# Differential attention of the sample group in chunks of 512 keys, two loads each

## The chip, the cores and the metric

The kernel runs on one core of a Trainium2 chip. The metric is the device time in microseconds (us) of the whole program. PE is the matrix engine (PEld its weight loads), DVE the vector engine, ACT the scalar engine, POOL the general one, SP the engine that only issues transfers. L12 is line 12 of the kernel before.

## The reference, cut to what matters

One step of a hybrid decoder layer for a prompt (1024 tokens) and a sample group (8 sequences of 4 new tokens, each with 4096 cached keys in pages). The changed part is the sample's differential attention over its cache:

```
k_all = concatenate([gather_pages(cache_k, page_table), kb])     # (8, 4096+4, 4 heads, 2, 64)
v_all = concatenate([gather_pages(cache_v, page_table), vb])     # (8, 4096+4, 4 heads, 128)
logits = einsum('bqhcd,bkhcd->bhcqk', q, k_all) * 64 ** -0.5 + bias
p = softmax(where(causal, logits, -inf))
o = einsum('bhqk,bkhe->bqhe', p[:, :, 0] - lam * p[:, :, 1], v_all)
```

The same stage does the sample's selective attention (an indexer scores all keys, the top 256 are kept by a mask) and the prompt's selective attention.

## The kernel before, in words

The stage that matters is `selective_and_sample_stage`, from about 598 to 1345 us. Two streams of steps run in it side by side on the same engines: the sample's walk (`Walk`, `sample_attention`) and the prompt's selective attention (`prompt_selective`). `beside` fixes their order: 366 steps of the walk and 128 of the prompt are merged so that both are through by the same share at any time. Every engine goes through its part of the merged list in order.

The prompt's steps are L (logits), E (exponentials), T (turned probabilities), V (values) for each of 8 blocks of queries and 4 head pairs; a block of index i has (i+1)*128 keys, so the steps grow.

The walk first scores the indexer (steps "i", "I"). Then come 34 chunks of kind B (differential attention: two groups g of four sequences, 16 chunks of 256 keys and one of the new keys each) and 18 of kind A (selective: 8 chunks of 512 keys and one of new keys in each group). For a chunk n of kind B the steps are:

- k (L1628, `turn_keys`): for each of four sequences j, PE turns the gathered keys by 8 transposes (L1648) into two PSUM banks; ACT copies each bank (128x512, L1767) to `kt`.
- s (L1651, `logits`): PE, 32 instructions of 256 columns for a chunk (L1668) to one PSUM bank; DVE then takes the maximum, ACT the exponentials (L1777), and a rescale factor.
- p (L1703): PE turns the probabilities (L1710), ACT copies them.
- o (L1713, `outputs`): PE multiplies with the gathered values (L1731), DVE adds to the sum (L1905).

The order is k(n+1) for j = 0, 1, 2, p(n), k(n+1) for j = 3, o(n), s(n+1). A chunk of new keys needs no turned keys. After each group, step "f" brings the group's result to the tokens (L1759).

Gathers are indirect DMAs on POOL's queue (L1526). A B unit of 256 keys needs 4 gathers of keys and 4 of values, 512 KB each; each of the eight slots of `kv` holds one unit. Keys of the next unit are gathered when the slot has been turned (`t_full`), its values when the outputs that read the slots are done (`pv_done`):

```python
elif j == 0:
    eng.wait_ge(pv_done, walk.units[walk.before(u)] + 1)
unit(u, 1, j)
```

A units take half a slot each, so two are in flight. On DVE the sample's top-k is cut into 67 slices; one is run after each "s" and "o" (`topk_slice`). The 66th makes the cut that SP moves (L1575), the 67th the mask (L1841 to L1849), which the first A chunk needs.

Of the kernel before, what the change touches and what calls it, by code (L numbers as in the profile page):

```python
# [21 lines left out]
P = 128  # L22
# [1379 lines left out]
class Walk:  # L1402
# [11 lines left out]
    def __init__(self):  # L1414
        self.chunks = []
        for kind, n_units in (("B", NCB), ("A", NCA)):
            for g in range(2):
                self.chunks += [(kind, g, c) for c in range(n_units)] + [(kind, g, -1)]
# [13 lines left out]
        self.units = [n for n, (kind, g, c) in enumerate(self.chunks) if c >= 0]  # L1432
        self.first_a = sum(self.chunks[n][0] == "B" for n in self.units)
# [8 lines left out]

    def first(self, n):
        return n == 0 or self.new(n - 1)

    def width(self, n):
        return NS if self.new(n) else P * RKB if self.chunks[n][0] == "B" else CH

    def unit(self, n):

        return sum(m < n for m in self.units)
# [5 lines left out]
    def before(self, u):  # L1457

        return u - 2 if u > self.first_a else u - 1

# [8 lines left out]
    def fills(self, step):  # L1469
# [3 lines left out]
        if step[0] == "k" and not self.new(step[1]):  # L1473
            return [step + (x,) for x in range(2 if self.chunks[step[1]][0] == "B" else 1)]
# [3 lines left out]
def sample_attention(nc, io, M, K, S):  # L1478
# [12 lines left out]
    kt = M.X[:, 4:8, :]  # L1491
    prob = S.sb("prob", [P, 2, CH])
# [23 lines left out]
    loaded = M.gathered  # L1516
    (t_full, t_read, i_done, relu_done, sc_mm, sc_done, w_mm, w_ready, s_done, st_done, d_done, p_ready, a_ready,
# [6 lines left out]
    def pool(eng):  # L1524
# [5 lines left out]
        def unit(u, v, j):  # L1530
            kind, g, c = chunks[walk.units[u]]
            if kind == "B":
                gather(4 * v + j, 0, 1024, kv_rows[kind, v], M.gather_b, (4 * g + j) * NCB + c)
# [3 lines left out]
        def keys(u):  # L1537
            for j in range(4):
                if u == 0:
                    eng.wait_ge(t_full, fill["i", NCI - 1, 0, 1, j] + 1)  # L1540
                else:
                    n = walk.units[walk.before(u)]
                    eng.wait_ge(t_full, fill["k", n, j, 1 if chunks[n][0] == "B" else 0] + 1)
                unit(u, 0, j)

        def values(u):
            for j in range(4):
                if u == 0:
                    eng.wait_ge(t_full, fill["i", NCI - 1, 1, 1, j] + 1)
                elif j == 0:  # L1550
                    eng.wait_ge(pv_done, walk.units[walk.before(u)] + 1)
                unit(u, 1, j)
# [24 lines left out]
    def pe(eng):  # L1577
# [53 lines left out]
        def turn_keys(n, j):  # L1631
# [3 lines left out]
            u = walk.unit(n)  # L1635
            eng.wait_ge(loaded[walk.half(u)][j], 16 * walk.arrivals(u))
            if kind == "A":
                t = bank(("k", n, j, 0))
# [5 lines left out]
            for x in range(2):  # L1644
                t = bank(("k", n, j, x))
# [6 lines left out]
        def logits(n):  # L1652
# [3 lines left out]
            if not walk.new(n):  # L1656
                eng.wait_ge(t_read, fill["k", n, 3, 1 if kind == "B" else 0] + 1)
            if n:
                eng.wait_ge(p_ready, n)
            if kind == "B":  # L1660
# [4 lines left out]
                else:  # L1665
                    for m in range(4):
                        for j in range(4):
                            last = nc.tensor.matmul(M.PS[32 * j:32 * j + 32, L0, 0:w], M.QBB[:, m, 4 * g + j, :],  # L1668
                                                    kt[:, j, m * w:(m + 1) * w], start=(m == 0), stop=(m == 3))
                if c == NCB - 1:  # L1670
                    for r in range(RKB):
                        last = nc.tensor.matmul(M.PS[:, L0, r * P + 64:(r + 1) * P], K("ident"),
# [40 lines left out]
        def outputs(n):  # L1713
            kind, g, c = chunks[n]
            w = walk.width(n)
            kw = 512 if kind == "B" else P
            if n:
# [1062 lines left out]
```

## Time and profile before

| | |
|---|---|
| median of 3 runs | 2798.57 us (2796.87 to 2798.85) |
| profiled execution | 2806.35 us |
| its span, first to last instruction | 2804.6 us |
| mean granted PE clock | 0.947 |
| PE busy | 2479.4 us, 88% |
| DVE, ACT, POOL busy | 38%, 23%, 18% |
| bytes moved by POOL's gathers (queue q0) | 176.19 MB |

Busy time is that of instructions; PE's idle time in a stretch is its length less PE's busy time. The granted clock is a share of 2.4 GHz; 0.5 is 1.2 GHz. In timelines, "idle before" names what ended the idle time of the engine just before a row.

### The profile page before, as it was taken

To read this page: it belongs to the slowest core of one execution; us is meant where nothing else is said; L and a number is where in the kernel's file an instruction comes from. 1 tells how busy PE (TensorE), PEld (TensorE's weight loads), DVE (VectorE), ACT (ScalarE), POOL (GpSimd) and SP (SyncE) were. 2 spreads that over 40 slices of the span, in tenths; PEclk is the share of its full clock that TensorE was granted. 3 is DMA by queue.
4 is the path that set the end of the run, shared out by engine and by line. 5 is a ranking of instruction groups with operands and counts; after the bars stand their busy time and mean duration, and the time that the engine had idled before them with its cause. 6 is when DMAs were issued, how large, how long until landed. Compare 5 with 4: busy or idle time off the path is not lost. (4 is left out here: it accounts for less than half of the span.)

```text
span 2804.6 us, 31636 instructions
## 1 busy us (share of the span) xinstructions
PE 2479.4 (88%) x12321; PEld 1544.8 (55%) x12321; DVE 1069.8 (38%) x2316; ACT 657.9 (23%) x1627; POOL 507.4 (18%) x622
## 2 busy tenths in 40 slices
PE   6999987867887887788697975989999999989999
PEld 4644435643554554456343452456666666668888
DVE  4479988831665666434121140311212112110000
ACT  2321114544543544344010141111101101100000
POOL 1120221122664555564000100000000000000000
PEclk9999998977998999899898998999999999999999
DMA  4212000034997988564302003021111111021100
GB/s 127 69 58 69 27 5 34 1 121 140 338 338 250 326 297 278 150 169 133 137 1 102 3 1 135 16 56 38 38 38 38 35 34 38 23 92 55 55 16 14
DMA packets 145343, 273.03 MB, mean 97 GB/s; under 512 B 13905, under 2 KB 81674, under 8 KB 145162
## 3 DMA queue, kind: packets, MB, share of 16 engines
q0 software_dynamic: 49408, 176.19, 18.5%
q1 hardware_dynamic: 94588, 90.50, 9.9%
q10 hardware_dynamic: 1200, 4.33, 0.4%
q8 instruction: 100, 1.64, 0.2%
q14 instruction: 47, 0.39, 0.0%
HBM read 257.23 MB, written 13.61 MB: 97 GB/s over the span
## 5 line engine op out<-in xcount | busy, mean ns | idle before, releaser
L595 PE MATMUL PS<-X,XT 128*128 128x512 f32 (+5 forms) x864 | 331.9, 540 | 4.4 <-DMA X<-w_in 4.4
L2548 PE MATMUL PS<-XT,ffn_wg 128*128 128x352 f32 x1056 | 323.4, 464 | 0.9 <-DMA ffn_wg<-w_gate 0.9
L2558 PE MATMUL PS<-XT,ffn_wu 128*128 128x352 f32 x1056 | 316.0, 459 | 0.0
L2558 PEld LDWEIGHTS PS<-XT,ffn_wu 128*128 128x128 f32 x1056 | 200.7, 190 | 111.7
L2548 PEld LDWEIGHTS PS<-XT,ffn_wg 128*128 128x128 f32 x1056 | 198.7, 191 | 109.8 <-issue 6.6
L595 PEld LDWEIGHTS PS<-X,XT 128*128 128x128 f32 (+1 forms) x864 | 155.3, 184 | 167.1 <-issue 140.7
L1767 ACT COPY X<-PS 128x512 f32<-128x512 f32 x352 | 193.8, 592 | 217.3 <-PE PS L1648 132.5
L839 DVE TENSOR_SCALAR_CACHE_REDUCE mask<-score,cand 128x384 bf16<-128x384 f32 (+2 forms) x198 | 181.5, 942 | 3.2
L1648 PE MATMUL PS<-ident_f,XT 128*128 128x128 f32 x1024 | 148.0, 290 | 35.3 <-ACT X L1767 31.0
L2037 PE MATMUL PS<-dn_w,H 128*128 128x256 f32 x704 | 155.6, 383 | 8.6 <-DMA dn_w<-w_down 8.6
L1648 PEld LDWEIGHTS PS<-ident_f,XT 128*128 128x128 f32 x1024 | 119.7, 148 | 63.6 <-issue 57.3
L2037 PE MATMUL PS<-XT,H 128*128 128x256 f32 x704 | 153.3, 380 | 0.0
L2037 PEld LDWEIGHTS PS<-dn_w,H 128*128 128x128 f32 x704 | 134.9, 192 | 29.2 <-DMA dn_w<-w_down 9.1
L1526 POOL DMA_INDIRECT XT<-cache_b_k,gather_b x128 | 120.1, 939 | 155.2 <-PE PS L1648 122.3
L2037 PEld LDWEIGHTS PS<-XT,H 128*128 128x128 f32 x704 | 133.4, 190 | 19.6 <-DVE X L2062 0.8
L2601 DVE TENSOR_SCALAR ffn_gc<-ffn_gb,cols 128x1072 f32<-128x1072 f32 x22 | 18.4, 838 | 329.6 <-ACT ffn_gb L2579 329.6
L1526 POOL DMA_INDIRECT XT<-cache_b_v,gather_b x128 | 120.0, 938 | 79.5 <-PE PS L1731 49.4
L2062 DVE TENSOR_TENSOR X<-PS,X 128x256 f32<-128x256 f32 (+1 forms) x36 | 15.2, 423 | 309.5 <-PE PS L2037 309.0
L1731 PE MATMUL PS<-XT,sa_pt 128*32 128x512 f32 (+1 forms) x1024 | 87.9, 476 | 23.0 <-DMA XT<-cache_b_v,gather_b 18.8
L2223 DVE TENSOR_TENSOR X<-PS,X 128x512 f32<-128x512 f32 (+1 forms) x36 | 24.8, 688 | 146.6 <-PE PS L2155 146.6
L1332 DVE TENSOR_REDUCE sa_a_negmax<-PS 128x1 f32<-128x128 f32 (+7 forms) x64 | 45.8, 753 | 79.6 <-PE PS L1016 79.1
L1905 DVE SCALAR_TENSOR_TENSOR sa_oacc<-sa_oacc,sa_alpha,PS 128x512 f32<-128x512 f32 (+1 forms) x48 | 29.5, 614 | 119.1 <-PE PS L1731 112.2
(370 smaller groups left out, 3294.5 us busy)
## 6 DMA issues: line engine op xcount, KB each, us to landing
ffn_wg<-w_gate SPq DMA_DIRECT2D x22, 512.0 KB, 3.7
ffn_wu<-w_up SPq DMA_DIRECT2D x22, 512.0 KB, 3.6
X<-w_in SPq DMA_DIRECT2D x4, 2048.0 KB, 7.9
XT<-w_down SPq DMA_DIRECT2D x2, 2816.0 KB, 13.9
X<-x_prompt ACTq DMA_DIRECT2D x8, 512.0 KB, 7.3
wo_w<-w_out SPq DMA_DIRECT2D x4, 1024.0 KB, 9.6
X<-x_prompt SPq DMA_DIRECT2D x8, 512.0 KB, 12.8
ms_keys<-cache_mem_k SPq DMA_DIRECT2D x8, 512.0 KB, 5.0
```

Source lines behind the costliest of these rows:

```text
L595: last = nc.tensor.matmul(M.PS[0:n, s % 3, 0:chunks[j].width], XT[:, c, t * P:t * P + n], w[:, j % 2, c, 0:chunks[j].width], start=(c == 0 ...
L839: self.link.send(nc.vector.tensor_scalar(self.mask[:, sc], self.score[:, sc], as_float[:, x:x + 1], 0.0, op, ALU.add, accum_out=self.count ...
L1332: nc.vector.tensor_reduce(negmax[:, e:e + 1], slot(e, 0, nk), axis=AX.X, op=ALU.max, negate=True).then_inc(max_done, 1)
L1526: nc.gpsimd.indirect_dma_start(kv[:, slot, half * 512:half * 512 + n], None, src, bass.IndirectOffsetOnAxis(ap=table[:, col:col + 1], axis ...
L1648: last = nc.tensor.transpose(t[:, q * P:(q + 1) * P], kv[:, j, r * 512 + m * P:r * 512 + (m + 1) * P], K("ident"))
L1731: last = nc.tensor.matmul(M.PS[32 * j:32 * j + 32, L1, 0:kw], pt[:, n % 2, q * P + 32 * j:q * P + 32 * j + 32], kv[:, 4 + j, r * kw:(r + 1 ...
L1767: nc.scalar.copy(dst, M.PS[0:dst.shape[0], T0 + x % 2, 0:dst.shape[1]]).then_inc(t_read, 1)
L1905: nc.vector.scalar_tensor_tensor(oacc[:, 0:kw], oacc[:, 0:kw], alpha[:, x], M.PS[:, L1, 0:kw], ALU.mult, ALU.add).then_inc(o_done, 1)
L2037: last = nc.tensor.matmul(M.PS[:, s % 4, 0:ncol], lhs(c, t), w[q % 2][:, c, :], start=(c == 0), stop=(c == kc - 1))
L2223: nc.vector.tensor_tensor(x, M.PS[0:n, s % 4, :], x, ALU.add).then_inc(added, 1)
L2548: last = nc.tensor.matmul(M.PS[:, G0 + x, 0:TW], wg[:, f % 2, c, :], XT[:, c, x * TW:(x + 1) * TW], start=(c == 0), stop=(c == KC - 1))
L2558: last = nc.tensor.matmul(M.PS[:, U0 + x, 0:TW], wu[:, f % 2, c, :], XT[:, c, x * TW:(x + 1) * TW], start=(c == 0), stop=(c == KC - 1))
```

## The change

Chunks of kind B have 512 keys (8 a group) and are fetched as two loads of 256: steps k and o carry a load v. The turned keys of both loads of a chunk are kept at once (`kt`, the unused half of `rel` and a new tile `kt_more`); one s and one p serve both loads; the outputs of both add up in one PSUM bank. The walk has 334 steps. The order of a chunk is k(n+1, load 0) for j = 0, 1, 2, p(n), k(n+1, load 0) for j = 3, o(n, load 0), k(n+1, load 1) for all j, o(n, load 1), s(n+1). Each gather is issued at the walk's step whose completion frees its slot. DVE runs a top-k slice after steps p and the first o too. Values of load 1 go to the slots that the outputs of load 0 read.

```diff
@@ Walk.__init__
-        for kind, n_units in (("B", NCB), ("A", NCA)):
+        for kind, n_chunks in (("B", NCB // 2), ("A", NCA)):
@@
-        self.steps += [("k", 0, j) for j in range(4)] + [("s", 0)]
+        self.steps += self.turns(0, 0) + self.turns(0, 1) + [("s", 0)]
         for n in range(end + 1):
-            keys = [("k", n + 1, j) for j in range(1 if self.new(n + 1) else 4)] if n < end else []
-            self.steps += keys[:3] + [("p", n)] + keys[3:] + [("o", n)]
+            keys = self.turns(n + 1, 0)
+            self.steps += keys[:3] + [("p", n)] + keys[3:] + [("o", n, 0)] + self.turns(n + 1, 1)
+            if self.loads(n) == 2:
+                self.steps.append(("o", n, 1))
             if n < end:
                 self.steps.append(("s", n + 1))
@@
+    def loads(self, n):
+        return 0 if self.new(n) else 2 if self.chunks[n][0] == "B" else 1
+
+    def following(self, u):
+        return [x for x in range(u + 1, min(u + 3, len(self.units))) if self.before(x) == u]
@@ sample_attention
+    kt_more = S.sb("kt_more", [P, 2, 1024])
@@
+    def pair_of_heads(j, x):
+        if x == 0:
+            flat = kt[:, j, :]
+        elif j < 2:
+            flat = rel[:, 1, 1024 * j:1024 * j + 1024]
+        else:
+            flat = kt_more[:, j - 2, :]
+        return flat.rearrange("p (m n) -> p m n", m=2)
@@ pool
-        for u in range(len(walk.units)):
-            keys(u)
-            if u:
-                values(u - 1)
-        values(len(walk.units) - 1)
+        for v in range(2):
+            for j in range(4):
+                eng.wait_ge(t_full, fill["i", NCI - 1, v, 1, j] + 1)
+                unit(0, v, j)
+        for step in steps:
+            if step[0] == "k" and not walk.new(step[1]):
+                u, j = walk.units.index(step[1:3]), step[3]
+                eng.wait_ge(t_full, fill[walk.fills(step)[-1]] + 1)
+                for x in walk.following(u):
+                    unit(x, 0, j)
+            elif step[0] == "o" and not walk.new(step[1]):
+                eng.wait_ge(pv_done, walk.outs[step[1:]])
+                for x in walk.following(walk.units.index(step[1:])):
+                    for j in range(4):
+                        unit(x, 1, j)
@@ pe, outputs(n, v)
+            blocks = [(2 * v + r, r) for r in range(RKB)] if kind == "B" else [(q, 4 * walk.half(u) + q) for q in range(4)]
+            for q, r in blocks:
                 for j in range(4):
                     last = nc.tensor.matmul(M.PS[32 * j:32 * j + 32, L1, 0:kw],
                                             pt[:, n % 2, q * P + 32 * j:q * P + 32 * j + 32],
-                                            kv[:, 4 + j, r * kw:(r + 1) * kw], start=(q == 0), stop=(q == w // P - 1))
+                                            kv[:, 4 + j, r * kw:(r + 1) * kw], start=(q == 0), stop=(q == 3))
@@ act
-                    j, x = key[2:]
-                    turned(key, kt[:, j, x * CH:(x + 1) * CH])
+                    v, j, x = key[2:]
+                    if chunks[n][0] == "B":
+                        o = v * P * RKB
+                        turned(key, pair_of_heads(j, x)[:, :, o:o + P * RKB])
@@ dve
+            elif step[0] == "p" or step[0] == "o" and step[2] < walk.loads(step[1]) - 1:
+                topk_slice(1)
```

## Rows read from the trace of the kernel before

**Rows 1.** Stretches: us, busy PE, PEld, DVE, ACT, POOL, PEclk, DMA share, GB/s.
```profile
694.10:881.80 187.70, 153.22 (x1386) 96.54 (x1386) 118.87 (x228) 87.54 (x226) 108.66 (x116) 0.94 0.93 334
881.80:915.90 34.10, 28.87 (x169) 18.38 (x169) 14.61 (x28) 11.84 (x29) 10.30 (x11) 0.71 0.47 149
915.90:1119.00 203.10, 171.71 (x1595) 110.21 (x1598) 129.09 (x233) 95.56 (x233) 113.78 (x121) 0.95 0.87 305
1119.00:1158.30 39.30, 27.05 (x144) 14.32 (x144) 20.32 (x33) 8.57 (x22) 16.48 (x17) 0.73 0.41 115
1158.30:1331.30 173.00, 150.95 (x1469) 103.28 (x1469) 71.77 (x158) 83.68 (x189) 101.71 (x105) 0.94 0.57 161
```

**Rows 2.** PE timeline, end of the first group: start, length, [idle before].
```profile
870.02 1.92 PE L1731 MATMUL PS<-XT,sa_pt 128*32 128x512 f32 x16 [0.56 <-DMA XT<-cache_b_v,gather_b]
...
881.83 3.64 PE L1731 MATMUL PS<-XT,sa_pt 128*32 128x512 f32 x16 [4.73 <-DMA XT<-cache_b_v,gather_b]
```

**Rows 3.** POOL timeline, gathers of values between those outputs.
```profile
872.24 0.94 POOL L1526 DMA_INDIRECT XT<-cache_b_v,gather_b  x1 [1.57 <-PE PS L1731]
...
875.97 0.93 POOL L1526 DMA_INDIRECT XT<-cache_b_v,gather_b  x1 [0.30 <-issue]
```

**Rows 4.** Landing times, gathers issued at 872 to 877 and 900 to 905.
```profile
DMA to landing us min/median/max: 5.7/5.7/5.7
...
DMA to landing us min/median/max: 5.1/5.2/5.3
```

**Rows 5.** PE timeline, one chunk of differential attention.
```profile
941.79 1.92 PE L1731 MATMUL PS<-XT,sa_pt 128*32 128x512 f32 x16
943.53 1.91 PE L1668 MATMUL PS<-X,QBB 128*32 128x256 f32 x32
...
950.18 1.06 PE L1648 MATMUL PS<-ident_f,XT 128*128 128x128 f32 x8 [1.12 <-ACT X L1767]
951.64 0.41 PE L1710 MATMUL PS<-ident_f,sa_prob 128*128 128x128 f32 x2 [0.40 <-ACT X L1767]
...
954.14 1.92 PE L1731 MATMUL PS<-XT,sa_pt 128*32 128x512 f32 x16
```

**Rows 6.** PE timeline, logits of 512 keys in the selective part.
```profile
1189.74 1.04 PE L1680 MATMUL PS<-X,QBA 128*32 128x512 f32 x8
```

**Rows 7.** ACT groups by form, 900 to 1110 and 1158 to 1331.
```profile
L1777 ACT ACTIVATE sa_prob<-PS,sa_nmax 128x256 f32<-128x256 f32 x15 | 7.2, 479 | 7.1 <-DVE sa_nmax L1887 7.1
...
L1777 ACT ACTIVATE sa_prob<-PS,sa_nmax 128x512 f32<-128x512 f32 x15 | 10.4, 691 | 7.0 <-DVE sa_nmax L1887 6.9
```

**Rows 8.** PE timeline, steps L and T of the prompt's sixth block.
```profile
1093.68 1.56 PE L1273 MATMUL PS<-KTA,QTA 64*128 64x512 f32 x8
...
1096.79 1.93 PE L1668 MATMUL PS<-X,QBB 128*32 128x256 f32 x32
...
1105.72 1.47 PE L1285 MATMUL PS<-ident_f,X 128*128 128x128 f32 x12
```

**Rows 9.** DVE and PE timeline, where the sample's mask is made.
```profile
1130.83 0.35 DVE L1841 TENSOR_SCALAR sa_work<-sa_cand,sa_cut 128x256 f32<-128x256 f32 x1 [4.57 <-DMA sa_cut<-sa_cut_t]
...
1137.77 0.71 DVE L1849 TENSOR_SCALAR sa_mask<-sa_work 128x1056 bf16<-128x1056 f32 x1
...
1141.28 2.82 PE L1285 MATMUL PS<-ident_f,X 128*128 128x128 f32 x12 [10.73 <-DVE X L1341]
```

**Rows 10.** POOL and PE timelines, first differential chunk.
```profile
677.61 0.94 POOL L1526 DMA_INDIRECT XT<-cache_b_k,gather_b  x1 [25.77 <-PE PS L1648]
...
683.02 0.94 POOL L1526 DMA_INDIRECT XT<-cache_b_k,gather_b  x1 [0.46 <-PE PS L1648]
...
694.10 3.64 PE L1731 MATMUL PS<-XT,sa_pt 128*32 128x512 f32 x16 [2.96 <-DMA XT<-cache_b_v,gather_b]
```

**Rows 11.** PE timeline, two more waits.
```profile
746.11 1.93 PE L1731 MATMUL PS<-XT,sa_pt 128*32 128x512 f32 x16 [2.54 <-DMA XT<-cache_b_v,gather_b]
...
905.81 1.92 PE L1759 MATMUL PS<-X,const 128*32 128x512 f32 x2 [4.29 <-DVE X L1913]
```

More of the change, by code:

```diff
@@ L1415, in __init__ @@
         self.chunks = []
-        for kind, n_units in (("B", NCB), ("A", NCA)):
+        for kind, n_chunks in (("B", NCB // 2), ("A", NCA)):
             for g in range(2):
-                self.chunks += [(kind, g, c) for c in range(n_units)] + [(kind, g, -1)]
+                self.chunks += [(kind, g, c) for c in range(n_chunks)] + [(kind, g, -1)]
         self.steps = []
@@ L1431, in __init__ @@
         self.news = [n for n in range(end + 1) if self.new(n)]
-        self.units = [n for n, (kind, g, c) in enumerate(self.chunks) if c >= 0]
-        self.first_a = sum(self.chunks[n][0] == "B" for n in self.units)
+        self.units = [(n, v) for n in range(end + 1) for v in range(self.loads(n))]
+        self.first_a = sum(self.chunks[n][0] == "B" for n, v in self.units)
+        self.outs = {step[1:]: x + 1 for x, step in enumerate(s for s in self.steps if s[0] == "o")}
         self.fill, x = {}, 0
@@ L1441, in new, with turns @@
         return self.chunks[n][2] < 0
+    def loads(self, n):
+        return 0 if self.new(n) else 2 if self.chunks[n][0] == "B" else 1
+    def turns(self, n, v):
+        if n == len(self.chunks) or v and self.loads(n) < 2:
+            return []
+        return [("k", n, v, j) for j in range(1 if self.new(n) else 4)]
     def first(self, n):
@@ L1446, in width @@
     def width(self, n):
-        return NS if self.new(n) else P * RKB if self.chunks[n][0] == "B" else CH
-    def unit(self, n):
-        return sum(m < n for m in self.units)
+        return NS if self.new(n) else CH
     def half(self, u):
@@ L1473, in fills @@
         if step[0] == "k" and not self.new(step[1]):
-            return [step + (x,) for x in range(2 if self.chunks[step[1]][0] == "B" else 1)]
+            return [step + (x,) for x in range(self.loads(step[1]))]
         return [step] if step[0] == "p" else []
@@ L1530, in unit @@
         def unit(u, v, j):
-            kind, g, c = chunks[walk.units[u]]
+            n, half = walk.units[u]
+            kind, g, c = chunks[n]
             if kind == "B":
-                gather(4 * v + j, 0, 1024, kv_rows[kind, v], M.gather_b, (4 * g + j) * NCB + c)
+                gather(4 * v + j, 0, 1024, kv_rows[kind, v], M.gather_b, (4 * g + j) * NCB + 2 * c + half)
             else:
                 gather(4 * v + j, walk.half(u), 512, kv_rows[kind, v], M.gather_a, (4 * g + j) * NCA + c)
[L1537 to L1552, printed above, removed]
         for h in range(NCI):
@@ L1656, in logits @@
             if not walk.new(n):
-                eng.wait_ge(t_read, fill["k", n, 3, 1 if kind == "B" else 0] + 1)
+                eng.wait_ge(t_read, fill[walk.fills(walk.turns(n, walk.loads(n) - 1)[-1])[-1]] + 1)
             if n:
@@ L1711, in turn_probabilities, with outputs @@
                 last.then_inc(t_full, 1)
-        def outputs(n):
+        def outputs(n, v):
             kind, g, c = chunks[n]
-            w = walk.width(n)
             kw = 512 if kind == "B" else P
-            if n:
-                eng.wait_ge(o_done, n)
-            if n and walk.first(n):
-                eng.wait_ge(mixed, walk.news.index(n - 1) + 1)
-            eng.wait_ge(t_read, fill["p", n] + 1)
+            if v == 0:
+                if n:
+                    eng.wait_ge(o_done, n)
+                if n and walk.first(n):
+                    eng.wait_ge(mixed, walk.news.index(n - 1) + 1)
+                eng.wait_ge(t_read, fill["p", n] + 1)
             if walk.new(n):
@@ L1753, in pe @@
             elif step[0] == "o":
-                outputs(step[1])
+                outputs(*step[1:])
             else:
@@ L1800, in act @@
                 for key in walk.fills(step):
-                    j, x = key[2:]
-                    turned(key, kt[:, j, x * CH:(x + 1) * CH])
-                if n and step[2] == 0:
+                    v, j, x = key[2:]
+                    if chunks[n][0] == "B":
+                        o = v * P * RKB
+                        turned(key, pair_of_heads(j, x)[:, :, o:o + P * RKB])
+                    else:
+                        turned(key, kt[:, j, 0:CH])
+                if n and step[2:] == (0, 0):
                     exps(n - 1)
```

29 lines of the change are left out of this document (16 added, 13 removed).

## The prediction

> **What bounds the kernel now.** I read the page first: PE is busy for 88% of the span and its slices never fall below seven tenths for long, so whatever lengthens PE's path in the changed stage lengthens the kernel. Then I cut the stage of the sample's attention at its outputs [rows 1]. The two groups of differential attention take 187.7 and 203.1 us, PE idle for 34.5 and 31.4 us of them, the gathers at 334 and 305 GB/s. Both groups have 16 chunks of 256 keys. The first group, where the prompt's blocks are small, does 12.5 us a chunk, the second 13.5.
>
> The timelines show what ends the wait of each chunk. There is one place for a chunk's values. POOL can only issue the four gathers of the next values once the outputs that read the last ones are done; then they are issued 1.24 us apart and land 5.1 to 5.7 us after issue [rows 3, 4]. From the start of one output (870.02) to the earliest start of the next (881.83) this is 1.9 of output, 0.3, 3.7 of issue, 5.7 of landing: 11.6 to 11.8 us, and there PE waits 4.73 us for it [rows 2]. I call this the value loop. It is a floor under every load of values, whatever PE does. The other floor is PE's own chain [rows 5]: output 1.74, logits 1.85, four steps of turned keys at about 1.4, turned probabilities 0.5, one wait of 1.1 in which ACT does the exponentials, together 10.2 us without the prompt's steps (9.3 where those fill the waits). With some 2.4 prompt steps a chunk it is at or over the value loop. So at present both floors lie close together in every chunk, and neither wastes the other.
>
> **What changes, part by part.** The number of loads of values stays 32, and each still waits for the outputs before it, so the value loop stays at 11.8 us per load. Gathers, turns and copies of keys stay in number and size too (two copies of 128x512 for each of four slots and load). What changes is how PE's work is spread between outputs.
>
> *Saved per 512 keys.* One exponential of 512 (0.69) for two of 256 (2 x 0.48) [rows 7], with it one read of its sum and one rescale on ACT; on PE one wait of 1.12 [rows 5] instead of two, so about 0.9 us. Logits: a group of eight instructions of 512 columns takes 1.04 us with its lead [rows 6], thirty-two in a row about 3.55, against 2 x 1.85 [rows 5]. Nothing on DMA.
>
> *Spread.* Between the outputs of a chunk's first and second load (the short half) PE has output 1.75 and four steps of keys, 7.2 us, plus two prompt steps. Between the second and the next chunk's first (the long half) it has output 1.75, logits 3.55, four steps 4.2 to 5.6, probabilities 0.65 (four for two), waits 0.7 to 1.5: 12.0 us plus 2.6 prompt steps. The short half is below the value loop and is held at 11.8; its slack cannot be given to the long half, which is above it. A pair was 2 x 12.5 in the first group. It becomes 11.8 + 12.0 + prompt steps of the long half. The bytes do not decide: a pair moves 8.4 MB, at 334 GB/s [rows 1] 25.1 us, below that sum for nearly every pair.
>
> *First group.* Eight short halves and the long half ahead of the last chunk, which turns no keys, run at the value loop: 9 x 11.8 = 106. Six long halves: 6 x 12.0 = 72, their prompt steps 10.7 (worked out by the spreading rule, blocks 1 to 3, sized by the matmuls of each step), 2 of waits for ACT. Together 191 against 187.7: +3.
>
> *Second group.* 106 + 72 + 19.4 of prompt steps (blocks 4 and 5) + 5 of waits = 202.6 against 203.1: 0.
>
> *Start.* The keys of the second load can only be gathered as those of the first are turned, issues 677.6 to 683.0 [rows 10]. They land at 683.2 to 688.6, are turned by 689.7, the logits end at 693.8, and turns, probabilities and prompt steps bring the first output to about 702.6 instead of 694.1. The wait of 2.96 for values there goes, since these are now issued before the second keys. +8.
>
> *Between the groups.* Four more steps of keys (5.8) and longer logits (1.7) before the first output of the second group, 0.9 of prompt steps; the wait of 4.29 for DVE [rows 11] now lies behind these: +4.
>
> *Mask of the sample.* DVE runs the top-k in slices, one after each step s and o. Before, the mask's slice starts in the step after the last output, waits until 1130.83 for the cut to be moved and ends at 1138.5; step T of the prompt waits 10.73 us for it [rows 9]. The output itself ended near 1122.6. With slices at the steps p and o as well, the count puts the cut two slices earlier, and its transfer lies under the two last value loops; the 7.6 us of mask start right after the last output. The wait shrinks to about 4.5: -6.
>
> *Selective part.* The 128 prompt steps are spread over 334 sample steps instead of 366. When differential attention ends 80 have been issued instead of 84, so a whole L, E, T, V of the sixth block moves into the part where PE is busy for 151 of 173 us [rows 1]. L is 3.1 (1093.68 to 1096.79), T 1.47, V as T [rows 8]; with a wait, +7.
>
> *Clock.* An output after an idle of 2.96 or 4.73 us ran at 1.2 GHz, 3.64 us for 1.92 [rows 2, 10]; after 2.54 it ran at 2.4 GHz [rows 11]. Short halves idle for 11.8 - 7.2 - their prompt steps, over 2.9 us in about nine of fifteen. Nine times 1.7 is 15 us, on the path because the long half follows. The groups now lose about 21 us to the half clock (granted 0.94 and 0.95 [rows 1]), and I let 6 of it go, as its waits fall into the slack: +9.
>
> *Unknown costs.* The copy of turned keys now writes two pieces of 256. No row shows it; I take nothing, as the elements are the same. From above it can cost no more than splitting did for the exponentials, 0.27 each, 8 in each of 12 long halves, 26 us. A landing at 5.1 instead of 5.7 takes 0.6 from eighteen value loops, 11 us.
>
> **Sum:** 3 + 0 + 8 + 4 - 6 + 7 + 9 = +25 to +26. The profiled execution took 2806.35 us (span 2804.6); its span becomes about 2831. The median of the runs is 2798.57, 8 below that execution, and the change carries over: 2825. This case alone reaches from +8 to +45.
>
> **Rivals.**
> *Values land early (faster).* The value loop decides only if a gather needs its 5.1 to 5.7 us. If those are queueing behind key gathers, fewer at a time will land sooner. Against it: those at 900 had little ahead of them and took 5.1 [rows 4]. If a landing fell to 3.3, eighteen loops would save 2.4 each, 43 us, and the clock's 9 would go: 26 - 52 = -26, 2773. It ends on the faster side from a landing of about 4.2 down. The Trainium skill (DMA: Bandwidth & Descriptors, the anatomy of one DMA on the gpsimd path) puts a transfer at 2.0 us plus its bytes over 436 GB/s; for 512 KB that is 3.2 us, and the sum by it would be this rival's. The trace does not agree, with 5.1 at the least in rows 4. Chance 0.17.
>
> *The waits vanish into the slack (no change).* PE's 66 us of idle in the two groups are mostly waits for ACT and DVE behind the prompt's exponentials. If those in the long halves, some 40% or 26 us, move into the short halves, where slack hides them, the sum is 0: 2799. For it: ACT has less to do. Against it: DVE and ACT get the prompt's work in the same order. Chance 0.14.
>
> *The clock falls in every short half (slower still).* If all fifteen fall and the spell outlasts the output into the logits, each costs about 3 us, 45 instead of 9: +62, 2861; with half the copies' bound it is the same size. Chance 0.09.
>
> The forecast itself has 0.60. A measurement of this kernel can tell about 0.2%, 5.6 us, from no change. Slower: 0.60 + 0.09; same 0.14; faster 0.17. The range from 2788 to 2850 leaves out the outer part of the first and last rival.
>
> **What would show it.** In the profile after: outputs (instruction PS<-XT,sa_pt) in pairs, 11.6 to 12 us apart within a chunk and 13 to 18 between chunks; a wait for the DMA of cache_b_v ahead of almost every second output, 2 to 4 us; outputs of 3.6 us behind several; landing still 5 to 6 us; first output near 702; the wait for the mask near 4.5; the selective part some 7 us longer. If the short halves measure under 10.5 us or no wait for values shows, the prediction falls.

## The result and the profile after

The changed kernel is slower. Six executions of each: 2831.5 us after (2825.8 to 2836.1) and 2797.7 us before (2792.4 to 2798.9), ratio 1.0123 with an interval of 1.0107 to 1.0138, about +34 us. The prediction said 2825, between 2788 and 2850, slower. The profiled execution took 2826.95 us (span 2825.0), 20.6 above the profiled one of before.

The first view is the stage cut into stretches at its outputs, as in [rows 1]: the start, the first group, the way to the second, the second group, the way to the gated branch (what the prediction calls the selective part), and that branch. Columns: stretch, its us, busy PE, PEld, DVE, ACT, POOL with their instruction counts, granted TensorE clock, DMA share, GB/s.

```profile
598.00:700.80 102.80, 71.70 (x472) 38.30 (x472) 11.38 (x31) 49.68 (x81) 33.07 (x35) 0.82 0.53 182
700.80:906.80 206.00, 151.93 (x1083) 81.66 (x1086) 103.82 (x179) 78.01 (x185) 105.90 (x113) 0.87 0.83 292
906.80:942.10 35.30, 29.27 (x209) 18.15 (x209) 21.85 (x39) 16.40 (x38) 14.44 (x15) 0.94 0.62 210
942.10:1148.60 206.50, 160.86 (x1250) 94.64 (x1249) 109.92 (x183) 83.56 (x185) 110.11 (x117) 0.92 0.83 291
1148.60:1182.00 33.40, 29.31 (x152) 15.79 (x156) 18.39 (x29) 8.73 (x23) 16.09 (x16) 0.72 0.41 119
1181.80:1354.80 173.00, 153.29 (x1524) 103.44 (x1525) 75.99 (x167) 85.71 (x196) 101.48 (x105) 0.97 0.57 161
```

Most of the loss stands in one row. The first group went from 187.7 to 206.0 us, while PE had less to do in it (151.9 us busy for 153.2) and ran at 0.87 of its clock instead of 0.94. The first output came at 700.78 instead of 694.10, the second group takes 3.4 more, and the way to the gated branch 6.2 less. The last output of the branch moved from 1331.3 to 1354.8, +23.5.

What PE waits for, between the first differential output and the last, before and after. Columns: waiting line and releaser, us in total, times, longest.

```profile
PE PS L1648 <- ACT X L1767: 30.0, 46, 2.5
PE PS L1731 <- DMA XT<-cache_b_v,gather_b: 18.8, 9, 4.8
PE PS L1710 <- ACT X L1767: 9.5, 21, 1.7
```

```profile
PE PS L1752 <- DMA XT<-cache_b_v,gather_b: 59.0, 16, 10.1
PE PS L1667 <- ACT X L1791: 24.6, 52, 2.2
PE PS L1730 <- ACT X L1791: 4.5, 8, 1.5
```

The two views are cut at different ends: the one after leaves out the wait of 7.88 us ahead of the last output, the one before takes in the 2.96 us ahead of its first. Counted alike, PE waits 66.8 us for values, in 17 waits, where it waited 15.9 in 8. The wait rose by 51 us and comes in every chunk of 512 ahead of its second output, and once more ahead of the last chunk's first. The waits for ACT fell by about 10. The PE timeline of one chunk shows where (start, length, idle before and releaser in brackets). It answers to [rows 2, 5]:

```profile
838.92 1.93 PE L1752 MATMUL PS<-XT,sa_pt 128*32 128x512 f32 x16
840.78 1.09 PE L1667 MATMUL PS<-ident_f,XT 128*128 128x128 f32 x8
...
845.70 1.07 PE L1667 MATMUL PS<-ident_f,XT 128*128 128x128 f32 x8 [1.03 <-ACT X L1791]
846.60 0.82 PE L1285 MATMUL PS<-ident_f,X 128*128 128x128 f32 x6
851.50 3.64 PE L1752 MATMUL PS<-XT,sa_pt 128*32 128x512 f32 x16 [4.08 <-DMA XT<-cache_b_v,gather_b]
854.88 2.83 PE L1687 MATMUL PS<-X,QBB 128*32 128x512 f32 x16
...
859.35 1.09 PE L1667 MATMUL PS<-ident_f,XT 128*128 128x128 f32 x8
...
867.58 0.64 PE L1752 MATMUL PS<-XT,sa_pt 128*32 128x512 f32 x4
```

The short half, 838.92 to 851.50, is 12.6 us long with PE out of work from 847.4. The long half, to 867.58, is 16.1 with hardly a gap. It begins with an output at half clock, the first sixteen logits take 2.83 us instead of 1.92, and output and logits together take 7.85, to 859.35. At full clock that is 1.74 [rows 5] and 3.57 (below), 5.3. POOL's timeline and the landing of the gathers that it issues in this short half (answering to [rows 3, 4]; min, median, max):

```profile
841.15 0.94 POOL L1550 DMA_INDIRECT XT<-cache_b_v,gather_b  x1 [3.09 <-PE PS L1752]
...
844.88 0.94 POOL L1550 DMA_INDIRECT XT<-cache_b_v,gather_b  x1 [0.30 <-issue]
...
DMA to landing us min/median/max: 5.5/6.2/6.5
```

Over both groups the landing of values is 5.0/5.8/7.9 us (min, median, max of 124 gathers); before it was 5.1/5.7/7.8. The chain of output, four issues and a landing did not get shorter.

### The profile page after: what moved, and what is told of

It reads as the page before. It is cut to its first block and busy times, and to the rows that moved or that the text cites. A ratio compares the mean times of both kernels' runs of the same rounds, so it can differ in the third digit from the quotient of the medians.

```text
span 2825.0 us, 30382 instructions
## 1 busy us (share of the span) xinstructions
PE 2475.7 (88%) x11809; PEld 1518.8 (54%) x11809; DVE 1048.3 (37%) x2236; ACT 647.5 (23%) x1563; POOL 507.0 (18%) x622
## 5 line engine op out<-in xcount | busy, mean ns | idle before, releaser
L1791 ACT COPY X<-PS 128x512 f32<-128x512 f32 x224 | 129.6, 589 | 274.8 <-PE PS L1667 183.5
L1667 PE MATMUL PS<-ident_f,XT 128*128 128x128 f32 x1024 | 140.1, 279 | 32.7 <-ACT X L1791 26.0
L1752 PE MATMUL PS<-XT,sa_pt 128*32 128x512 f32 (+1 forms) x1024 | 100.0, 526 | 72.6 <-DMA XT<-cache_b_v,gather_b 66.8
L1667 PEld LDWEIGHTS PS<-ident_f,XT 128*128 128x128 f32 x1024 | 111.5, 141 | 69.7 <-issue 57.3
L2092 DVE TENSOR_TENSOR X<-PS,X 128x256 f32<-128x256 f32 (+1 forms) x36 | 15.2, 423 | 309.4 <-PE PS L2067 308.9
L1752 PEld LDWEIGHTS PS<-XT,sa_pt 128*32 128x32 f32 x1024 | 30.5, 119 | 109.4 <-issue 109.1
## 6 DMA issues: line engine op xcount, KB each, us to landing
X<-x_prompt SPq DMA_DIRECT2D x8, 512.0 KB, 11.6
```

The lines of the kernel that those rows point to most:

```text
L1667: last = nc.tensor.transpose(t[:, q * P:(q + 1) * P], kv[:, j, r * 512 + m * P:r * 512 + (m + 1) * P], K("ident"))
L1752: last = nc.tensor.matmul(M.PS[32 * j:32 * j + 32, L1, 0:kw], pt[:, n % 2, q * P + 32 * j:q * P + 32 * j + 32], kv[:, 4 + j, r * kw:(r + 1 ...
L1791: nc.scalar.copy(dst, src).then_inc(t_read, 1)
```

## The experiments

All times stand beside runs of the kernel before on the same chip: 2799.4 us for e1 to e4, 2797.3 for e5 and e7 to e9, 2800.5 for e6 and e10, 2799.8 for e11. "First, way, second, way, branch" are the stretches above.

**e1, a second place for half of the values.** The values of a chunk's second load go, for two of the four slots, into rows of `rel` that are free then; their gathers are issued without a wait for the first load's output.

```diff
-            if kind == "B":
+            if kind == "B" and v and half and j < 2:
+                col = (4 * g + j) * NCB + 2 * c + half
+                nc.gpsimd.indirect_dma_start(rel[:, 0, 1024 * j:1024 * j + 1024], None, kv_rows[kind, v], ...)
+            elif kind == "B":
```

> The changed kernel, with a second place for the values of the second load for two of the four sequences (the half of the relu buffer that is free by then), so that after the first outputs only two gathers stand between them and the second outputs, not four. Bytes, matmuls, copies and order of steps as in the changed kernel. Value loop: the short halves go from 12.1 us to 1.9 + 0.3 + 1.2 + 5.5 = 8.9 or to PE's own 8 to 10, say 9.5; sixteen of them save about 40 us, the outputs at half clock mostly go too (10 us), while DMA now limits a pair to about 25: together 25 to 45 us off the changed kernel, so 2786 to 2806, near or below the kernel before. Rival (the cost is PE's heavier chain in the long half and the copies in two pieces): at most 5 us off, 2826 or more. Rival (landing gets longer when more gathers are in flight, DMA is the bound): short halves shrink but long halves grow by as much, under 10 us off.

Measured: 2778.2 us (ratio 0.9928, 0.9911 to 0.9944), 53 us under the changed kernel. Its stretches (first group, second group, branch):

```profile
702.20:870.50 168.30, 137.57 (x1083) 79.77 (x1083) 104.07 (x179) 78.27 (x185) 105.86 (x113) 0.97 0.93 352
905.20:1088.80 183.60, 153.04 (x1249) 92.12 (x1248) 109.81 (x183) 83.65 (x185) 110.32 (x117) 0.97 0.89 323
1121.70:1298.00 176.30, 156.50 (x1521) 106.05 (x1521) 76.16 (x167) 86.06 (x196) 101.51 (x105) 0.95 0.55 158
```

Short halves are 8.6 to 10.9 us, three outputs of 32 are slow (3.6 us) instead of thirteen, the clock is 0.97 in both groups, and the same bytes move at 352 GB/s instead of 292. The landing is no shorter (4.8/6.3/7.7). So it was not bytes and not the landing that held the short halves, but that the gathers could not be issued earlier.

**e2, the logits ahead of the second output.** The step s of the next chunk moves from the long half into the short one: 3.6 us of PE's work into the slack.

```diff
-            if self.loads(n) == 2:
-                self.steps.append(("o", n, 1))
-            if n < end:
-                self.steps.append(("s", n + 1))
+            tail = [("o", n, 1)] if self.loads(n) == 2 else []
+            nxt = [("s", n + 1)] if n < end else []
+            self.steps += nxt + tail
```

> The changed kernel with one step moved: the logits of the next chunk stand ahead of the second outputs instead of behind them. Same gathers, same places. Value loop: PE's logits (3.6 us) fill the idle of the short half and leave the long one; a short half stays at 12 to 12.5, a long one falls from 15.4 to about 12.3. 12 long halves times 3 is 36, and fewer outputs at half clock, 8: 30 to 45 us off the changed kernel, 2786 to 2801, equal to the kernel before or a little faster. Rival (PE's work, not where it stands, is the cost): within 5 us of 2831.

Measured: 2816.5 us (ratio 1.0065, 1.0048 to 1.0082), 15 under the changed kernel. Both groups:

```profile
700.60:898.70 198.10, 147.39 (x1094) 83.33 (x1095) 108.88 (x189) 78.79 (x185) 105.94 (x113) 0.91 0.85 304
935.60:1140.80 205.20, 158.00 (x1264) 94.38 (x1266) 117.86 (x192) 83.74 (x185) 110.15 (x117) 0.95 0.83 293
```

That is half of the least that was expected. The first group gains 8 us, the second 1, the way to the branch 9 (24.6 us), and the way between the groups loses 2. The unequal halves cost something, but less than the shared place: the short halves, which now hold the logits, are 12.4 to 17.3 us and the long ones 11.6 to 16.1, so with the work made more even both stand at or above the floor of the value loop, and PE still waits 51.8 us for values, of 66.8.

**e3, PE kept warm.** Three matmuls whose result nothing reads (into a bank that the logits write over) are put ahead of the second output, where PE waits for values.

```diff
+            if v:
+                for x in range(3):
+                    nc.tensor.matmul(M.PS[:, L0, :], K("ident"), pt[:, n % 2, :], start=True, stop=True)
```

> The changed kernel with three matmuls of 512 columns (2.6 us) on probabilities, into a bank that is free there, ahead of the wait for the second load's values; their result is used by nothing. Clock theory: the second outputs run in 1.92 instead of 3.64 us in most of the eleven chunks where they were slow, and the logits behind them start fast: about 2.5 us each, 20 to 28 off, 2803 to 2811. If the idle itself is the cost and the clock is a side effect: within 5 us of 2831, or up to 3 slower where idle was under 2.6.

Measured: 2825.2 us (ratio 1.0095, 1.0078 to 1.0112). Both groups:

```profile
701.40:894.20 192.80, 158.36 (x1127) 87.42 (x1127) 103.88 (x179) 78.16 (x185) 105.88 (x113) 0.98 0.88 311
929.90:1135.30 205.40, 173.18 (x1297) 99.85 (x1297) 109.86 (x183) 83.47 (x185) 110.15 (x117) 0.97 0.84 292
```

The clock is 0.98 and 0.97, and four outputs are slow instead of thirteen. The first group is 13 us shorter, the second 1. In the first group the long halves lost 14.2 us and the short ones grew by 1.1, so the half clock explains 13 of its 18 us. In the second the long halves lost 5.9 us and the short ones grew by 4.9: mainly where PE's idle time was shorter than the added matmuls (1.8 and 1.4 us in three short halves), these stand on the path themselves. There e3 shows only that no more than 6 us are the clock's.

The stage ended 13 us earlier, but the median fell by 6, which is neither the 20 to 28 us of the clock theory nor within the 5 of its rival. The rest of the program took 11 us more in this profile than in that of the changed kernel (1481.6 us behind the stage, for 1470.2), in a part that the edit does not touch; in the eleven other profiles it took 1469.6 to 1477.9 us. How much of the 13 us the other executions kept is not shown.

**e4, the order of the gathers alone.** The kernel before, 256 keys a chunk, with its gathers issued in the order of the walk's k and o steps as the changed kernel does.

```diff
-        for u in range(len(walk.units)):
-            keys(u)
-            if u:
-                values(u - 1)
-        values(len(walk.units) - 1)
+        ...
+        for step in steps:
+            if step[0] == "k" and not walk.new(step[1]):
+                ...
+                for x in walk.following(walk.units.index(n)):
+                    unit(x, 0, j)
+            elif step[0] == "o" and not walk.new(step[1]):
+                eng.wait_ge(pv_done, n + 1)
+                ...
```

> The kernel before, with only the second part of the change: gathers issued as the walk's steps complete instead of keys of a unit, then values of the one before. Chunks of 256 keys stay. Theory: the first values are gathered at 652 to 657 instead of 684 to 689, so the wait of 2.96 and the slow output there go, some 3 to 5 us off 2798; everything later is issued in the same order, 0. Rival (the new order of gathers is what costs): 20 us or more above 2798.

Measured: 2792.5 us (ratio 0.9982, 0.9970 to 0.9993), first output at 690.4 instead of 694.1, groups of 187.9 and 202.2 us. The ratio makes it 5 us (2 to 8 by the interval), and those to the better: the loss is not in the order but in the chunks of 512 and what comes with them. Of that, e5 tries the prompt's pace; the top-k slices at the steps p and o were not tried alone in the changed kernel.

**e5, the prompt at its old pace.** The changed kernel with as many prompt steps beside the differential part as before, so that none is left over for the branch.

```diff
-        order = beside(walk.steps, a_steps, lambda step: 1.0, lambda step: 1.0)
+        order = beside(walk.steps, a_steps,
+                       lambda step: 2.0 if step[0] in "ps" and walk.loads(step[1]) == 2 else 1.0, lambda step: 1.0)
```

> The changed kernel with the prompt's steps spread as before: steps s and p of a chunk of two loads count double, so 84 of the 128 prompt steps are issued by the end of differential attention, not 80. Step of the prediction on trial: four steps moved into the selective part cost 7 us. If so, 4 to 9 us off the changed kernel there (its last output relative to its first 166 instead of 173), against 1 to 3 more in differential attention: 2825 to 2830. If PE's busy time decides nothing in the selective part: within 3 us of 2831.

Measured: 2846.4 us (ratio 1.0155, 1.0125 to 1.0185), 15 over the changed kernel, where 2825 to 2830 was expected. First group:

```profile
699.40:912.30 212.90, 153.02 (x1085) 83.23 (x1085) 106.56 (x185) 78.90 (x186) 105.97 (x113) 0.87 0.80 282
```

The second is 212.7 us long, the branch 171.9. Against the two profiles of the changed kernel (the second is e9, below) the prompt steps left beside the differential part cost 7 us in the first group, 4 to 6 in the second and 4 to 5 between them (39.8 us), and brought the branch 1 to 4. The long halves have no slack for them.

**e9, the changed kernel a second time**, with no edit, beside e5, e7 and e8, to see how much its stretches move.

> The changed kernel once more, for a second profile. Its first profile was 20 us over that of before while the runs differ by 34. If the difference is scatter of the clock from execution to execution, 2825 to 2836 again, with the second outputs slow in another number of chunks than 13 and the sixteen short halves at 12.1 again.

Measured: 2831.7 us (ratio 1.0106, 1.0077 to 1.0135). First output 702.4, then 206.3, 35.0, 208.4, 32.5 and 176.2; short halves of 11.8 to 14.0 us (mean 12.4), 14 slow outputs, end of the branch at 1360.8 instead of 1354.8. One stretch moves by up to 3 us between these two executions (and by 4.5 in e6, below). Over the changed kernel and its variants (e1, e2, e3, e7, e9) the branch is 172.5 to 176.4 us, mean 174.0; in the kernels with the old pace (before, e4, e5, e6, e8, e10, e11) it is 168.7 to 174.0, mean 172.3.

**e7, e1 and e2 together.** One buffer had to move with them: the scratch of the mask's scan is in `kt_more` instead of `rel`. It is used behind the second group, where e7 lost nothing.

> The changed kernel with both edits: two more places for values and the logits of the next chunk ahead of the second outputs. If what the logits' place won by itself (15 us) was only the filling of the value loop's idle, it wins nothing once that idle is gone: 2773 to 2783, as with the places alone. If it wins by itself (earlier exponentials, fewer waits for ACT), 10 to 15 us below 2778.

Measured: 2796.3 us (ratio 0.9989, 0.9973 to 1.0004), 18 slower than e1 alone, where 2773 to 2783 was expected. It has groups of 183.3 and 193.2 where e1 has 168.3 and 183.6. PE's waits, first of e1 and then of e7:

```profile
PE PS L1775 <- DMA XT<-cache_b_v,gather_b: 27.1, 12, 6.6
PE PS L1689 <- ACT X L1814: 24.9, 52, 2.2
...
PE PS L1689 <- DMA XT<-cache_b_k,gather_b: 2.4, 3, 1.2
...
PE PS L1709 <- ACT sa_kt_more L1814: 0.7, 1, 0.7
```

```profile
PE PS L1774 <- DMA XT<-cache_b_v,gather_b: 17.1, 4, 5.5
PE PS L1688 <- DMA XT<-cache_b_k,gather_b: 14.6, 9, 3.8
PE PS L1708 <- ACT sa_kt_more L1813: 9.2, 11, 1.9
```

Once the wait for values is off the path, moving the logits up takes work from between the last copy of turned keys and their use: the logits now stand right behind that copy and wait for it (9.2 for 0.7 us), and the turns of the next keys come to stand ahead of their landing (14.6 for 2.4). PE was also busy for 12 us more in the two groups (302 for 291 us), at a granted clock of 0.94 and 0.95 for 0.97; how the loss divides between the waits and this is not shown. The same edit gave 15 us while the values bound, and cost 18 once they did not.

**e8, chunks of 256 with two places.** e4 with a second place for all four slots' values in every other chunk.

```diff
+            if kind == "B" and v and u % 2:
+                nc.gpsimd.indirect_dma_start(rel[:, j // 2, 1024 * (j % 2):1024 * (j % 2) + 1024], None, ...)
```

> The kernel before (chunks of 256 keys, gathers in the walk's order) with two places for the values of every sequence (the relu buffer, free in differential attention). It asks whether the gain of the two more places needs the chunks of 512. Theory of the value loop: in the first group it is a floor here too (12.3 a chunk), the second group is mostly PE's chain (13.5). Without it the first group falls to PE's 11 to 11.8 or the transfers' 12.4 at 334 GB/s: 0 to 15 us off the run with gathers in order (2792), the second group 0 to 5: 2775 to 2792. Rival (chunks of 512 are themselves worth nothing, the places everything): as fast as the changed kernel with places, 2778 or less. Rival (chunks of 512 worth 0.9 us a pair on PE): 2785 to 2792.

Measured: 2773.6 us (ratio 0.9906, 0.9879 to 0.9933).

```profile
690.00:862.50 172.50, 148.59 (x1388) 93.48 (x1387) 117.17 (x226) 88.80 (x228) 110.12 (x117) 0.97 0.98 357
891.60:1089.80 198.20, 171.32 (x1594) 110.59 (x1595) 127.93 (x232) 95.76 (x233) 114.17 (x121) 0.96 0.89 308
1127.00:1295.80 168.80, 146.70 (x1473) 99.36 (x1476) 71.75 (x158) 83.35 (x189) 102.20 (x105) 0.97 0.59 165
```

PE waits for no values any more. The place alone gives about 20 us against e4 (the ratios are 0.9906 and 0.9982) and no chunk of 512 is needed for it. Beside e1 the groups are 4 and 15 us longer: there the chunks of 512 show what they save on PE (137.6 for 148.6 us busy, 153.0 for 171.3). But e1 starts 12 us later, takes 5 us more between the groups (34.7 for 29.1) and 7 more in the branch, less 4 on the way, and so the two end within 5 us of each other, about what their intervals allow. With a second place on both sides the 34 us between the kernels are gone. Chunks of 512 with a second place for all four slots, not two, were not tried.

**e6, the mask one slice earlier.** The kernel before with one slice more of the sample's top-k, at the step p of the last gathered chunk.

```diff
+            elif step[0] == "p" and step[1] == 32:
+                topk_slice(1)
```

> The kernel before (blocks of 256 keys, gathers in their old order) with one alteration: one more slice of the top-256 selection, on the p step of the last gathered block of the second group, so that the slice that writes the cut and the slice that writes the mask each come one slice earlier. Theory (the mask step of the prediction: in the kernel before, the main matmuls wait for a mask that VectorE writes behind a 4.57 us wait for the cut's DMA; one slice earlier that DMA is covered by the last gathered block's output): the wait of the matmul on line 1285 for VectorE, 10.73 us before, falls to under 3, the stretch from the last differential output to the first output of the gated branch from 39.4 us to 33, all other stretches stay, and the time falls by 6 to 7 us, ratio 0.9975. Rival 1 (the time is given back in the selective branch, since its first keys or probabilities are then late): the stretch shortens by 6, the branch lengthens by as much, ratio 1.000. Rival 2 (the mask's 7 us on VectorE only move ahead of the evictions that the prompt's matmuls wait for): the stretch stays at 37 to 39, ratio 1.000.

Measured: 2793.2 us (ratio 0.9973, 0.9963 to 0.9984), -7. DVE's timeline at the mask and PE's at the prompt's step T, which answer to [rows 9]:

```profile
1120.21 0.35 DVE L1841 TENSOR_SCALAR sa_work<-sa_cand,sa_cut 128x256 f32<-128x256 f32 x1 [0.56 <-DMA sa_cut<-sa_cut_t]
...
1131.43 2.82 PE L1285 MATMUL PS<-ident_f,X 128*128 128x128 f32 x12 [1.04 <-DVE X L1341]
```

The wait for the cut is 0.56 us instead of 4.57, that of L1285 1.04 instead of 10.73, and the way to the branch 31.2 instead of 39.4. The profile also shows how far stretches scatter: ahead of the edit, where nothing was changed, the first group took 192.1 us for 187.7 and the way to the second 29.6 for 34.1, which cancels. The same rows in the changed kernel:

```profile
1153.04 0.56 DVE L1869 TENSOR_SCALAR sa_work<-sa_cand,sa_cut 128x256 f32<-128x256 f32 x1
...
1164.69 2.82 PE L1285 MATMUL PS<-ident_f,X 128*128 128x128 f32 x12 [1.04 <-DVE X L1341]
```

**e10, e8 with the mask of e6.** The edits of both.

> The kernel before with three alterations: gathers in the order of the walk, a second place for all four tiles of values in blocks of 256 keys (both as in the run e8_before_places, 2773.6 us, with 37.3 us between the last differential output and the first of the gated branch and an 11.1 us wait for the mask), and the mask a slice earlier (as in e6_mask_early). Theory (the two gains lie in different stretches and add): groups at 172 and 198 us as in e8_before_places, the transition at 31 to 33 instead of 37.3, 2767 us, ratio 0.988. Rival (with the places the second group's last values land earlier than the matmuls need them and VectorE is the bound in the transition, so the mask's 7 us are on the path wherever they stand): transition at 36 to 38, 2773 us, ratio 0.9905.

Measured: 2775.0 us (ratio 0.9902, 0.9887 to 0.9918), no better than e8, where 2767 was expected. The way is 34.3 us for 37.3, neither the 31 to 33 of the theory nor the 36 to 38 of its rival, and the branch took 174.0 for 168.7. The wait only changed its place:

```profile
1101.25 0.35 DVE L1861 TENSOR_SCALAR sa_work<-sa_cand,sa_cut 128x256 f32<-128x256 f32 x1 [4.15 <-DMA sa_cut<-sa_cut_t]
```

```profile
1110.32 0.37 PE L1725 MATMUL PS<-ident_f,sa_prob 128*32 128x128 f32 x1 [9.27 <-ACT X L1787]
1110.81 1.09 PE L1659 MATMUL PS<-ident_f,XT 128*128 128x128 f32 x4
1112.47 2.82 PE L1285 MATMUL PS<-ident_f,X 128*128 128x128 f32 x12 [0.57 <-DVE X L1341]
1115.22 1.12 PE L1741 MATMUL PS<-VBs,sa_ptn 32*128 32x512 f32 x2
1116.27 1.07 PE L1698 MATMUL PS<-X,QBA 128*32 128x512 f32 x8
```

With two places the last output follows the one before by 7.5 us, so the cut's transfer has no value loop to hide under. The mask stands ahead of the last short block's maximum on DVE, its exponentials wait for that, and PE for them.

**e11, the cut one chunk's step earlier still.** `step[1] == 31` for 32.

> The run e10_places_mask with its extra slice of the selection one block earlier (on the p step of block 31 instead of 32), so that the slice that writes the cut runs behind the maximum of block 32, not behind its exps; the mask stays where it was in e10. In e10 the slice of the mask still waited 4.15 us for the cut's DMA, VectorE stood still with it, and the matmul that turns the last short block's probabilities waited 9.27 us, for exps whose maximum stood behind the mask. Theory (that wait is the rest of the transition): the cut's DMA has landed when the last gathered output is done, the 4.15 us wait for it is under 1, the 9.27 us wait is 5 to 6, the stretch from the last differential output to the first of the gated branch falls from 34.3 to 30 to 31, and the time by 3 to 4 us, 2771 us, ratio 0.989. Rival (the stretch is bound by work that follows the mask, the prompt's evictions on VectorE and ScalarE, which gather behind it): 34 us and 2775 us as before; the differential groups, at 172 and 198 us, stay in both.

Measured: 2774.1 us (ratio 0.9903, 0.9886 to 0.9920), no change from e10 and not the 2771 that was expected. Mask and PE:

```profile
1097.11 0.56 DVE L1861 TENSOR_SCALAR sa_work<-sa_cand,sa_cut 128x256 f32<-128x256 f32 x1 [3.66 <-DMA sa_cut<-sa_cut_t]
```

```profile
1106.60 0.37 PE L1725 MATMUL PS<-ident_f,sa_prob 128*32 128x128 f32 x1 [7.85 <-ACT X L1787]
...
1111.50 2.07 PE L1741 MATMUL PS<-VBs,sa_ptn 32*128 32x512 f32 x2
1113.50 1.94 PE L1698 MATMUL PS<-X,QBA 128*32 128x512 f32 x8
...
1117.75 2.50 PE L1296 MATMUL PS<-X,VA 128*64 128x128 f32 x24
```

L1725 starts 15.9 us after the last output instead of 17.4, a gain of 1.4, less than the 3 to 4 expected; the cut's wait is hardly shorter. Behind the wait PE ran at half clock in both: in e10, above, four turns of keys took 1.09 us (0.63 just ahead of the wait) and the twelve of L1285 2.82, for 1.47 [rows 8]. But e10 was back at full clock from 1115.2, 4.9 us after the wait, and this execution stayed low up to 1120.2 (granted 0.52 from 1111.5 on), 13.6 us: four groups of matmuls took 2.07, 1.94, 1.91 and 2.50 us for 1.12, 1.07, 1.04 and 1.53, 3.7 us, and the way became 36.0. Whether a shorter wait pays here stays open.

## Why the prediction was right, and where its sizes were off

**The value loop as the floor: right, and shown.** The short halves were forecast at 11.8 us; the sixteen measure 11.8 to 13.3, mean 12.2 (the longest begins with a slow output). e1 lowers the floor and changes nothing else, and the short halves fall to 8.6 to 10.9 and the kernel by 53 us. The rival that values land early is refuted: the median landing is 5.8 for 5.7 before. The other floor, PE's chain before, is added up wrongly in the prediction (10.2 us, where its terms give 10.8); nothing in the sum rests on it. The Trainium skill (DMA: Bandwidth & Descriptors, the anatomy of one DMA on the gpsimd path) would by estimate give 3.2 us for such a gather; the trace does not agree, with 5.0 at the least (3.7, in e2, is the shortest of any run).

**First group, +3: what PE has to do was right, the clock was not.** Short halves add up to 96.6 us for 94.4; the six long halves to 94.2 for 84.7, and the one ahead of the last chunk to 15.2 for 11.8. This last one was forecast at the value loop and is in fact PE's own chain: an output at half clock, the prompt's V, logits, 1.9 us of waiting for exponentials, the prompt's L. All seven long halves begin with a slow output, six of 3.64 and one of 3.03. With the clock held up (e3) the group takes 192.8 us, where the sum without a clock term said 191.

**Clock, +9: the mechanism was right, the term was mis-sized.** It was to be nine slow spells at 1.7, less 6. There were thirteen slow outputs (fourteen in e9), eight of them in the first group and five in the second (the last of each group already outside its stretch), and a spell runs on into the logits, as the third rival had it: where they follow at once the first sixteen take 2.3 to 3.1 us for 1.92. Logits and the turn behind them, first after an output at full clock (3.57 us from start to start), then after a slow one (4.78):

```profile
957.17 1.92 PE L1687 MATMUL PS<-X,QBB 128*32 128x512 f32 x16
...
960.74 1.09 PE L1667 MATMUL PS<-ident_f,XT 128*128 128x128 f32 x8
...
1011.27 3.14 PE L1687 MATMUL PS<-X,QBB 128*32 128x512 f32 x16
...
1016.05 1.09 PE L1667 MATMUL PS<-ident_f,XT 128*128 128x128 f32 x8
```

Over the seven spells of the first group that adds up to 15 us of output and logits (seven outputs at 1.6, or 1.0 for the short one, and 4 in the logits), where the forecast had about nine in both groups net of 6. Net of the added matmuls e3 gives back 13 us in the first group and 1 in the second; in the long halves alone it is 14.2 and 5.9. So the term should have been some 14 to 20 us, not 9.

**Second group, 0: +3, partly by luck.** The long halves add up to 108.1 us for 108.2, but two errors cancel in it: the six took 93.4 for 96.4, slow outputs included, and the one ahead of the last chunk, forecast at the value loop, 14.8 for 11.8. The short ones add up to 98.3 for 94.4. The floor itself was taken 0.4 us too low: its landing of 5.7 came from one row at the end of the first group, and landings in the short half above are up to 6.5.

**Start, +8: +6.7 and +8.3 in the two profiles.** The order of gathers alone brings the start 2 to 4 us forward (690.1 to 693.3 in e4, e8, e10 and e11, for 694.1 and, in e6, 692.3), so the turns of the second load's keys cost about 10 beside that.

**Between the groups, +4: +1.3.** The stretch before is not typical in its profile: 34.1 us at a granted clock of 0.71, where e6 has 29.6 at 0.87 with the same wait of 4.3 for DVE. Against e6 the way is 5 to 6 us longer, against the profile of before 1.3. So the small number is in good part the clock of one execution.

**Mask, -6: -6.2**, and for the reason given, as e6 shows on the kernel before: a slice earlier, and the wait of 10.73 is gone. The size is in part luck: the wait shrank to 1.04 us, not to 4.5, and PE came to it 3.5 us later, behind more matmuls at half clock and a wait of 1.8 for ACT.

**Selective part, +7: fell.** It measured 0 in the first profile and +3 in the second; over all kernels with the new and the old pace the means are 1.6 us apart. The step that failed is that "a whole L, E, T, V of the sixth block moves into the part where PE is busy for 151 of 173 us" and lengthens it. PE's busy time there did rise, by 2.3 us (5.6 in e9); the steps went for the most part into its 22 us of idle. e5 shows the reverse: left in the differential part they cost more, 11 us and up in the groups.

**The unknown copy of two pieces: nothing.** ACT's copies of turned keys take 589 to 598 ns in the mean of each buffer, for 592 before, so the upper bound of 26 us was far out and the value taken (nothing) right.

**The sum.** The stage ended 23.5 us later in the first profile and 29.4 in e9, for +25 to +26 forecast; the errors (first group and clock together +18.2 for +12, second group +3.4 for 0, between the groups +1.3 for +4, start +6.7 for +8, branch 0 for +7) nearly cancel, and that is luck. The medians are 34 apart, the profiled executions 21: the profile of before was 8 above its median and that of after 5 below, and where in the program those lie isn't settled, since the part behind the stage moves by up to 12 us by itself.

**The rival of no change** had PE's waits for ACT vanish into the slack. They did fall, from 45 to 35 us over all lines, but the slack filled with the wait for values: 67 us for 16, counted alike.

## What to carry to other kernels

A buffer with one place sets a floor of output, issue and landing under every load. Uneven work around such a floor loses on both sides: the short part can't give its slack to the long part, so halving the number of a chunk's fixed steps bought nothing here until there was a second place. When the place is given, ask whether the larger chunk is still worth it: here chunks of 256 with two places (2773.6 us, the fastest with its two equals e10 and e11) were no worse than chunks of 512 with a second place for two of the four slots (2778.2 us). An edit that fills slack is good only while there is slack: putting the logits ahead gave 15 us with one place and took 18 with two.

## What the runs showed of the hardware

- PE's idle time under a floor still costs through the clock. After 2.8 to 4.6 us of it the next output mostly ran at 1.2 GHz (3.64 us for 1.92), and once at full clock, after 3.52 us. Behind waits of 9.27 us (e10) and 7.85 us (e11) PE ran at half clock in both, for 4.9 us in the one and 13.6 in the other. The length of the idle time alone tells neither whether the clock falls nor how long it stays low.
- The gathers moved 352 and 357 GB/s over a whole group (e1, e8) with a landing of 6.3 us in the median, longer than the 5.8 at 292 GB/s: what the changed kernel lacked was gathers of values in flight, not faster ones.
- A copy from PSUM written as two pieces of 256 took 589 to 598 ns, for 592 in one piece.
